# Four pair slots for the up weights and two for the down weights, in a hand-drawn memory map

**Trace summary.** The page is one execution under the profiler, slowest core; times in us unless marked ns, Lnnn a source line. Parts: engine busy times, 40 slices in busy tenths (PEclk is TensorE's granted clock), DMA queues, the critical chain, the costliest instruction groups (busy, mean ns, idle before and its releaser), DMA issues. The chain is left out here.

```text
span 1183.8 us, 12090 instructions
## 1 busy us (share of the span) xinstructions
PE 1029.1 (87%) x4496; PEld 527.8 (45%) x4496; DVE 392.4 (33%) x1179; ACT 219.4 (19%) x523; POOL 124.2 (10%) x104
## 2 busy tenths in 40 slices
PE   6999999898998887776999789999889997778677
PEld 4355555466443333336455445654664433333222
DVE  1022236474111111114366454554731111111116
ACT  4121221122111110110333532221121110100100
POOL 0000000001111111112233210000011111111100
PEclk9999999996999989997999979998879998888987
DMA  9600014039999999949400027000389999999643
GB/s 329 262 1 1 1 62 172 1 112 371 392 420 420 420 419 420 421 173 319 165 3 3 4 110 299 19 18 19 126 353 416 419 419 420 422 420 418 274 162 145
DMA packets 66459, 276.73 MB, mean 234 GB/s; under 512 B 18931, under 2 KB 22996, under 8 KB 39969
## 3 DMA queue, kind: packets, MB, share of 16 engines
q1 hardware_dynamic: 50528, 252.99, 53.0%
q0 software_dynamic: 9856, 17.91, 4.0%
q10 hardware_dynamic: 6016, 5.06, 1.4%
HBM read 269.02 MB, written 24.72 MB: 248 GB/s over the span
## 5 line engine op out<-in xcount | busy, mean ns | idle before, releaser
L1884 PE MATMUL bank<-l_more,l_e_xT 128*64 128x512 f32 x640 | 153.2, 633 | 33.7 <-issue 33.7
L1884 PE MATMUL bank<-shared,l_e_xT 128*64 128x512 f32 x416 | 100.3, 638 | 23.0 <-issue 10.8
L1968 DVE TENSOR_TENSOR l_e_hid<-l_e_sil,bank 128x256 f32<-128x256 f32 x33 | 13.9, 421 | 317.7 <-ACT l_e_sil L1948 317.7
L689 PE MATMUL bank<-shared,m_xT 128*128 128x512 f32 x256 | 112.7, 595 | 1.5 <-ACT m_xp L497 1.5
L1884 PEld LDWEIGHTS bank<-l_more,l_e_xT 128*64 128x64 f32 x640 | 56.2, 146 | 129.1 <-issue 129.1
L1948 ACT ACTIVATE l_e_sil<-bank 128x256 f32<-128x256 f32 x33 | 12.7, 384 | 410.7 <-PE bank L1884 410.7
L1182 PE MATMUL bank<-shared 128*128 128x512 f32 (+1 forms) x192 | 80.9, 576 | 6.2 <-ACT shared L944 6.2
L1977 DVE COPY l_e_y<-bank 128x512 f32<-128x512 f32 x66 | 45.7, 692 | 107.4 <-PE bank L1897 107.4
L1897 PE MATMUL bank<-l_more,l_e_hidT 128*64 128x512 f32 x320 | 73.1, 597 | 7.8 <-DVE l_e_hidT L1972 7.8
L1884 PEld LDWEIGHTS bank<-shared,l_e_xT 128*64 128x64 f32 x416 | 35.4, 147 | 86.2 <-issue 86.2
L689 PEld LDWEIGHTS bank<-shared,m_xT 128*128 128x128 f32 x256 | 47.6, 190 | 58.0 <-issue 56.2
(11 more groups left out here) (342 smaller groups left out, 1206.2 us busy)
## 6 DMA issues: line engine op xcount, KB each, us to landing
l_more<-in_expert_w SPq DMA_DIRECT2D x120, 1024.0 KB, 26.3
shared<-in_expert_w SPq DMA_DIRECT2D x78, 1024.0 KB, 24.1
shared<-in_w_in_even SPq DMA_DIRECT2D x4, 2048.0 KB, 21.7
m_wo<-in_w_out_even SPq DMA_DIRECT2D x1, 4096.0 KB, 27.9
x_rows<-x_tok SPq DMA_DIRECT2D x8, 512.0 KB, 2.6
shared<-in_w_in_odd SPq DMA_DIRECT2D x2, 2048.0 KB, 20.7
m1a_wo<-in_w_out_odd SPq DMA_DIRECT2D x1, 4096.0 KB, 13.3
c_y<-y_rows SPq DMA_DIRECT2D x4, 1024.0 KB, 9.8
```

The source lines that it names most:

```text
L689: mm = T.matmul(bank[c % 2][0:n, :], xT[:, k, t * P:t * P + n], w[c][:, k, :], start=(k == 0), stop=(k == KT - 1))
L1884: mm = T.matmul(UP_PS[SLOTS * c:SLOTS * (c + 1), :], xT[:, k, SLOTS * c:SLOTS * (c + 1)], W.w13(places[c])[:, :, k, :], start=(k == 0), st ...
```

**Starting point.**

| what | value |
|---|---|
| median of three runs | 1189.23 us (1183.91 to 1190.36) |
| the profiled execution, its time and its span | 1185.7 us, 1183.8 us |
| TensorE matmul busy | 1029.1 us, 87% of the span |
| VectorE, ScalarE, GpSimd busy | 33%, 19%, 10% |
| expert weights, 198 transfers of 1,024 KB | median 24.1 and 26.3 us from issue to landing |
| gathers of token rows, 32 | median 8.4 us from issue to landing |
| last product of the expert stage, layer 0 and layer 1 | starts at 526.71 and 1134.98 us |
| read and written | 276.73 MB by DMA |

**Computes.**

```python
def hier_moe(h, wg, bg, we, be, w1, w3, w2):
    ...
    y = grouped_experts(x, eid, gate, w1, w3, w2)
    ...
# inside grouped_experts, for the rows of one expert e:
    hid = jax.nn.silu(xb @ w1[e]) * (xb @ w3[e])     # w1, w3: 1024 x 256
    y = (hid @ w2[e]).astype(jnp.float32)            # w2: 256 x 1024
```

**Change tried.** Tiles get addresses by hand: one region for four slots of a pair's up weights, one for two slots of a pair's down weights, and the rest for everything else; the mixers' tiles are laid over slots that are not loaded yet. The mixer now loads the up weights of pairs 0 and 1. The routing stage loads the down weights of pairs 0 and 1 and the up weights of pairs 2 and 3. In the expert stage each reload of up weights goes four pairs ahead and each reload of down weights two pairs ahead. The load of the routing's constant table moves to a later place in the mixer, and the clearing of the gather buffer waits for the routing's logits.

```diff
-NBUF = 6
+SLOT13, SLOT2 = 4, 2
+W13, W2 = 2 * KT * 2 * DE, 2 * 2 * DM
+MAP = {"ident": 0, "gates": 128, "x_tok": 144, "first": 5264, "second": 5264 + SLOT13 * W13, "rest": 5264 + SLOT13 * W13 + SLOT2 * W2, "end": 53214}
...
+    def w13(self, pair, c):
+        return self.S.slot13[pair % SLOT13][:, c, :].rearrange("p (i k n) -> p i k n", i=2, k=KT)
+    def w2(self, pair, c):
+        return self.S.slot2[pair % SLOT2][:, c, :].rearrange("p (f n) -> p f n", f=2)
+    def load13(self, sp, pair, experts=None):
+        for c in range(2):
+            e = 2 * pair + c if experts is None else experts[c]
+            for i, name in enumerate(("expert_w1", "expert_w3")):
+                sp.dma_start(self.w13(pair, c)[:, i, :, :], ...).then_inc(self.in13[pair % SLOT13], 16)
...
 # both mixers
-            W.load_first(sp, range(2))
+            W.load13(sp, 0)
+            W.load13(sp, 1)
...
 # routing stage
-                W.load_first(sp, range(2, NBUF - 1))
+                W.load2(sp, 0)
+                W.load2(sp, 1)
+                W.load13(sp, 2)
+                W.load13(sp, 3)
             def _(pool):
+                pool.wait_ge(R.ready, NT)
                 nc.gpsimd.memset(xg[:], 0.0).then_inc(xg_zero, 1)
...
 # expert stage
-                for j in range(2):
-                    sp.wait_ge(xg_in[j], 16)
-                W.load_first(sp, [NBUF - 1])
-                for b in range(NBUF // 2, PEELED):
-                    done = b - NBUF // 2 + 1
-                    sp.wait_ge(h_ps, done)
-                    for c in range(2):
-                        W.load13(sp, 2 * b + c, place(2 * b + c))
-                    sp.wait_ge(y_ps, done)
-                    for c in range(2):
-                        W.load2(sp, 2 * b + c, place(2 * b + c))
+                for b in range(SLOT13, PEELED):
+                    sp.wait_ge(h_ps, b - SLOT13 + 1)
+                    W.load13(sp, b)
+                    sp.wait_ge(y_ps, b - SLOT13 + 1)
+                    W.load2(sp, b - SLOT13 + SLOT2)
+                for b in range(PEELED - SLOT13 + SLOT2, PEELED):
+                    sp.wait_ge(y_ps, b - SLOT2 + 1)
+                    W.load2(sp, b)
...
+                    up_done = sp.value_load(need[0:1, bass.ds(b, 1)], min_val=1, max_val=NPAIR)
+                    down_done = sp.value_load(need[0:1, bass.ds(b + (MAXB - PAIRS), 1)], min_val=1, max_val=NPAIR)
+                    sp.wait_ge(h_ps, up_done)
+                    W.load13(sp, PEELED, e)
+                    sp.wait_ge(y_ps, down_done)
+                    W.load2(sp, PEELED, e)
```

More of the change, by code:

```diff
@@ L112, in __call__, with __init__, rest @@
         return self.tile[:, at:at + width]
+class Span:
+    def __init__(self, nc, prefix, first, last):
+        self.nc, self.prefix, self.at, self.last = nc, prefix, first, last
+    def __call__(self, name, shape, dt=F32):
+        size = -(-int(np.prod(shape[1:])) // 8) * 8
+        assert self.at + size <= self.last, (name, self.at, size, self.last)
+        tile = self.nc.alloc_sbuf_tensor_at(self.prefix + name, shape, dt, offset=SBUF + 4 * self.at)
+        self.at += size
+        return tile[:]
+def rest(nc, prefix, first, last=None):
+    return Span(nc, prefix, MAP["rest"] + first, MAP["end"] if last is None else MAP["rest"] + last)
 class Stage(ExitStack):
@@ L149 @@
 class Weights(Stage):
-    W13, W2 = KT * 2 * DE, 2 * DM
     def __init__(self, nc, S, layer):
         super().__init__(nc, f"w{layer}_")
[L159 to L191, removed]
+        self.S, self.layer = S, layer
+        self.in13 = [self.sem(f"in13_{j}") for j in range(SLOT13)]
+        self.in2 = [self.sem(f"in2_{j}") for j in range(SLOT2)]
+    def w13(self, pair, c):
+        return self.S.slot13[pair % SLOT13][:, c, :].rearrange("p (i k n) -> p i k n", i=2, k=KT)
+    def w2(self, pair, c):
+        return self.S.slot2[pair % SLOT2][:, c, :].rearrange("p (f n) -> p f n", f=2)
@@ new lines, in load13, with load2 @@
+    def load13(self, sp, pair, experts=None):
+        for c in range(2):
+            e = 2 * pair + c if experts is None else experts[c]
+            for i, name in enumerate(("expert_w1", "expert_w3")):
+                sp.dma_start(self.w13(pair, c)[:, i, :, :], self.S.d[name][self.layer, bass.ds(e, 1), :, :].rearrange("e (p k) n -> p (e k) n", k=KT)).then_inc(self.in13[pair % SLOT13], 16)
+    def load2(self, sp, pair, experts=None):
+        for c in range(2):
+            e = 2 * pair + c if experts is None else experts[c]
+            sp.dma_start(self.w2(pair, c), self.S.d["expert_w2"][self.layer, bass.ds(e, 1), :, :].rearrange("e (p f) n -> p (e f) n", f=2)).then_inc(self.in2[pair % SLOT2], 16)
@@ L200 @@
 class Logits:
-    FIRST = 2 * (Weights.W13 + Weights.W2)
     def __init__(self, nc, S, W, order, banks):
         self.nc, self.S, self.W, self.order, self.banks = nc, S, W, order, banks
[L206 to L210, removed]
-        self.first, self.width = S.places["group route"]
-        self.bias = part[:, at:at + NG + NE]
-        self.table = part[:, at + NG + NE:at + NG + NE + self.width]
-        self.loaded, self.turned, self.copied, self.ready = (W.sem("logits_" + x) for x in ("loaded", "turned", "copied", "ready"))
+        prefix = f"lg{W.layer}_"
+        self.first, self.width = S.places["group route"]
+        self.ring = rest(nc, prefix, 0)("ring", [P, 2, KT, P])
+        self.table = rest(nc, prefix, TABLE, ROUTER)("table", [P, self.width])
+        small = rest(nc, prefix, ROUTER, INDEX)
+        self.wr, self.bias = small("wr", [P, KT, NG + NE]), small("bias", [P, NG + NE])
+        self.loaded, self.tabled, self.turned, self.copied, self.ready = (W.sem("logits_" + x) for x in ("loaded", "tabled", "turned", "copied", "ready"))
     def load(self, sp):
@@ L221, in load, with load_table @@
         sp.dma_start(self.bias[:, NG:], self.S.d["router_expert_b"][layer:layer + 1, :].to_broadcast([P, NE])).then_inc(self.tabled, 16)
-        sp.dma_start(self.table, self.S.d["constants"][:, self.first:self.first + self.width]).then_inc(self.tabled, 16)
+    def load_table(self, sp):
+        sp.dma_start(self.table[:], self.S.d["constants"][:, self.first:self.first + self.width]).then_inc(self.tabled, 16)
     def constant(self, name):
@@ L357, in even_mixer @@
     with Stage(nc, "m0_") as ctx:
-        sb, sem = ctx.sb, ctx.sem
-        C = Constants(nc, ctx, S, "even", "m0_const")
-        w = [S.shared[:, c * KT * 512:(c + 1) * KT * 512].rearrange("p (k n) -> p k n", k=KT) for c in range(4)]
+        sem, A = ctx.sem, MAP["first"]
+        sb = Span(nc, "m0_", A, A + 2 * W13)
+        w = [sb(f"w{c}", [P, KT, 512]) for c in range(4)]
+        wo = Span(nc, "m0_", MAP["second"], MAP["rest"])("wo", [P, KT, DM])
+        sb = rest(nc, "m0_", 6136)
         wg = sb("wg", [P, KT, 32])
-        wo = sb("wo", [P, KT, DM])
-        xT = sb("xT", [P, KT, TOK])
         wgu = sb("wgu", [P, GH * GK])
@@ L367, in even_mixer @@
         one_row = sb("one_row", [1, TOK // 2])
[L368 to L375, removed]
+        sb = rest(nc, "m0_", 0)
         xp = sb("xp", [P, 4, 512])
         hist = xp[0:15, 3, :]
+        v = sb("v", [P, 3, VW])
+        mixT = sb("mixT", [P, 4, P])
+        sq = mixT
+        C = Constants(sb, S, "even", "const")
+        sb = Span(nc, "m0_", A + 2 * W13, A + 3 * W13)
+        qk = sb("qk", [P, 3, QK])
+        r = sb("r", [P, 3, VW])
         la = sb("la", [P, NT, 256])
@@ L388, in even_mixer @@
         sT = sb("sT", [P, GH, P])
+        co = sb("co", [P, VW])
+        er = co
+        sb = Span(nc, "m0_", A + 3 * W13, A + 4 * W13)
+        xT = sb("xT", [P, KT, TOK])
+        ln = RowNorm(nc, sb, sem, "mix", 2)
+        pw = sb("pw", [P, 4, P])
+        state = sb("state", [P, 2, 2, GV])
+        state_s = sb("state_s", [P, 2, 2, GV])
+        pscale = sb("pscale", [P, 4])
+        gn = sb("gn", [P, 1])
         ssq = sb("ssq", [P, GH])
         rs, rh, rq = sb("rs", [P, GH]), sb("rh", [P, GH]), sb("rq", [P, GH])
[L391 to L395, removed]
         def cat(j):
@@ L434, in _ @@
             for j, t in enumerate(ORDER):
+                if j == 3:
+                    sp.wait_ge(p_c, NT)
+                    R.load_table(sp)
                 sp.wait_ge(ln.done, j + 1)
@@ L833, in odd_mixer @@
     with Stage(nc, "m1_") as ctx:
-        sb = ctx.sb
+        front, late, back = (Span(nc, "m1_", MAP["first"] + i * W13, MAP["first"] + (i + 2) * W13) for i in (0, 2, 4))
+        sb = late
+        back.last = MAP["end"]
         qT = sb("qT", [P, MH, TOK])
@@ L841, in odd_mixer @@
         with Stage(nc, "m1w_") as wc, ExitStack() as inner:
-            w = [S.shared[:, KT * FIRST[c]:KT * (FIRST[c] + FW[c])].rearrange("p (k n) -> p k n", k=KT) for c in range(3)]
-            at = KT * (FIRST[2] + FW[2])
-            xT = S.shared[:, at:at + KT * TOK].rearrange("p (k n) -> p k n", k=KT)
+            w = [front(f"w{c}", [P, KT, FW[c]]) for c in range(3)]
```

(98 more changed lines are left out.)

23 lines of the change are left out of this document (9 added, 14 removed).

**Predicted.** The weight stream, not TensorE, was taken to bound the expert stage. Per layer, -5 + 2.5 + 5 made layer 0 about 2 us slower, layer 1 about -1; forecast 1190 us, range 1178 to 1202.

**After the run.** Slower: a run takes 1.1% more time than it did.

The changed kernel took 1203.07 us (median of four runs, 1199.34 to 1204.02) against 1188.69 us (1183.91 to 1190.36) of the kernel before: 1.0111 times as long, 95% interval 1.0067 to 1.0155. A later repeat of the same kernel, ten runs, gave 1197.3 us (1192.0 to 1203.99) and a ratio of 1.0054 [1.0024, 1.0085]. So it is slower, by 0.5% to 1.1%; the median of all fourteen runs is 1198.6 us, 9 to 10 us more than before.

What follows compares the result with a forecast made beforehand.

Steps and rivals of the forecast that it cites:

- two transfers fewer in the stream: Expert stage: the mixer fetches eight transfers instead of six, taking two per layer out of the weight stream; 5.0 us gained per layer.
- a late first gather: Start of the expert stage: the first gather lands among more weight traffic; 2 to 3 us allowed, 2.5 us in the sum.
- the end of the stage: End of the expert stage: TensorE finishes later after the last byte, losing 3 to 7 us; 5 us in layer 0's sum.
- the weight stream sets the pace: Expert stage: a pair's six transfers need 15.1 us at 418 GB/s, while TensorE with data at hand needs 12.67 us.
- the work left at the end: Expert stage's end: ten transfers (25 us, 29 with gathers) follow pair 12's down weights, while TensorE has 41.7 us to do.
- its price in layer 0: Layer 0's end: TensorE finishes 13 to 17 us after the last byte instead of about 10, losing 3 to 7 us.
- the start, where I had allowed 2 to 3 us: Routing stage: twelve transfers issued instead of nine delay the first gather by 2 to 3 us; the pause moves but stays.
- layer 1, taken as 1 us faster: Layer 1: about -1 us, since the seventeenth pair still waits for its slot and 7.99 us of loading.
- The slower case that was named: Both layers: three tail pairs' up products take 8.78 instead of 7.07 us, start slips 3 us each; 1203 us.

**Why the prediction was right or wrong.**

The forecast was 1190 us, no change, in a range of 1178 to 1202 us. The four runs gave 1203.07 us, just outside; ten later runs gave 1197.3 us, inside. In both sets the kernel is slower, which had been given a chance of 0.32, and no change 0.45.

**Main cause.** The order and the time of the weight loads made the kernel slower, not the memory map. With the map and all mixers of the change but three up slots and three down slots, and the last two early loads held back until the first gathers had landed, the kernel took 1183.8 us, against 1188.6 us of the kernel before in the same comparison and 1197 to 1203 us of the change. The expert part of both layers, from the first weight load of the routing stage to the last down products, took 549.8 us before, 559.1 and 558.3 us in two profiles of the change, and 544.9 us with that ring. Holding the four loads of pair 3's up weights back until the gathers had landed gave back 8.3 us of it, putting the reload of the down weights ahead of that of the up weights 4.5 us, both 13.7 us.

**The sum, layer by layer.** The forecast took 5 us off each layer for two transfers fewer in the stream and added 2.5 us for a late first gather; 5 us more for the end of the stage made layer 0 2 us slower, and layer 1 was put at 1 us faster, which leaves 1.5 us for the end there. Measured were 3.1 and 6.3 us slower, in the repeat 2.8 and 5.7 us. How that splits is an estimate. In the 60 us from the routing stage's first load the DMA engines moved 31 GB/s less than before in layer 0 (340 against 371) and 24 GB/s less in layer 1 (349 against 373); at 418 GB/s that is 4.4 and 3.4 us of stream for the start. With the 5 us as forecast, 3.7 and 7.9 us are left for the end. So layer 0 came out near its forecast by luck, with a start put too low and an end put too high, and most of the miss is the end of layer 1.

**Right: the weight stream sets the pace.** In the steady part the DMA engines move 418 GB/s before and 419 GB/s after, and TensorE waits about as long, 53.7 us for weights ahead of the down products where it had been some 55 us ahead of the up products. (For 44.4 us of those 55 the profile names no releaser; in the ring of three and three the same wait, 55.9 us, is put down to the weights in full.)

**Right: the work left at the end. Too high: its price in layer 0.** The forecast said that after the late down weights of pair 12 TensorE still had 41.7 us of work. From the start of these products to the start of pair 15's down products it took 37.6 us in layer 0 (537.65 - 500.08) and 39.3 us in layer 1 (1131.12 - 1091.86), and 3.65 us to their end: 41.2 and 42.9 us. The forecast let layer 0 end 13 to 17 us after the last weights had landed, where it was 10 us before, and put the loss at 5 us. It ended 12.2 us after them, where it was 9.2 us before: 3.0 us. With the down reload first it was 10.0 us, with both edits 8.0 us.

**Wrong: the start, where I had allowed 2 to 3 us.** The term was mis-sized. The first two gathers of layer 0 landed 9.8 us after their issue instead of 6.8 us (medians), with twelve weight transfers issued ahead of them instead of nine. That much was in the sum. But TensorE then waited 1.35 us for the gather in layer 0 and 1.11 us in layer 1, where before it did not wait. In layer 0 its granted clock was 0.50 in the small products ahead of that, and before it was no higher than 0.55 there; but over the first up products it was 1.00 before in both layers and is 0.76 and 0.73 now, and they took 9.23 us in layer 0 and 9.71 us in layer 1 instead of 7.09 us in both. The two go together in all profiles: in the six layers with a wait of 1.02 us or more for the gather the first up products took 8.78 to 9.71 us, in the ten with no wait or one of 0.53 us 7.09 us.

The first reload hangs on their end: it came 41.6 us after the routing stage's first load instead of 36.8 us, by when the twelve transfers were through, and from 300 to 315 us the stream ran at 158 GB/s. With the four transfers held back until the gathers had landed, the first up products were back at 7.09 us and the first 60 us at 379 and 378 GB/s; the two layers took 4.8 and 3.5 us less than the mean of the two profiles of the change. So most of what had been counted as a gain, two transfers fewer in the stream and 5 us per layer, was spent there. Nor did the other kernels get all of it: with both edits, and with the ring of three and three, the two layers together gained 4.8 and 4.9 us against the kernel before, not 10.

The page "DMA: Bandwidth & Descriptors" of the Trainium skill, section "Queues, rings and completion order", says that a DMA engine takes turns between the queues that have work for it. The trace agrees: the first gather, on GpSimd's queue, landed at 299.85 us, ahead of the last two of the twelve weight transfers that SyncE had issued before it (302.9 and 305.4 us). How late the gathers land goes with what was issued ahead of them: 9.8 us with twelve transfers, 4.3 us with eight. On the clock, "TensorE: Matmul & The Clock Gate", Part 1, in the Trainium skill says that "the default state is throttled, and activity releases the throttle". The trace agrees: the products behind the wait ran slow, and those of the next pair took 7.07 us again.

**Wrong: layer 1, taken as 1 us faster.** It lost 6.3 us (291.9 against 285.6 us), layer 0 3.1 us. I had reasoned that the seventeenth pair waits for its slot anyway. But its load is issued when the up products of pair 15 end, so a delay of pair 15 goes straight through: from that end to the last down products it took 24.7 us before (1134.98 - 1110.24) and 24.7 us after (1153.80 - 1129.13). Also, before, layer 1 did not wait for the weights of pair 15 at all, so it had no slack that could hide a later end. The order of the reloads is the larger part of what made pair 15 late: with the down reload first layer 1 took 288.5 us, although the start of its stream was slower still (314 GB/s), and with both edits 284.4 us.

**The slower case that was named** came to 1203 us, the time of the first four runs, but not by its mechanism. It needed up products of 8.78 us in the last three pairs. They took 7.07 us there; the low clock came at the start, and in down products that had waited. Nor do its terms add up to 1203 us: 10.3 us for the tail and 3 us for the start in place of 2.5 us bring the forecast of 1190 to 1201 us. That the number fits is luck.

**Not the cause.** The waits that the change adds for ScalarE and GpSimd, put into the kernel before alone, gave 1187.8 us, 1.0005 [0.9976, 1.0034] of before. Outside the two stretches the two profiles of the unedited change were 9.1 and 9.9 us longer than the kernel before; with the same mixer code this was 3.9 us with the ring of three and three, 5.9 us with pair 3 held back, and nothing in the other two. In the medians of ten runs little of it shows: against the kernel before, the repeat, pair 3 held back, the down reload first, both edits and the ring of three and three moved by 7.6, 2.9, 4.6, -4.1 and -4.8 us, and their expert parts by 8.5, 0.6, 4.4, -4.8 and -4.9 us. Whether a part of the first four runs' 1203.07 us is owed to more than chance there stays open.

**What to carry to other kernels.**

Loading more ahead of time is a gain only while something keeps the queue filled behind it: look for what triggers the first reload, and for the small transfer (here a gather) that this trigger hangs on, and keep the bulk stream short until the small one has landed. When slots of different depth share one queue, the reload with the shorter lead belongs first, since in a stream that sets the pace every load waits for all that was issued before it; but see what that order does to the first reload, which here came 4.4 us later with it. And a load that hangs on the end of the stage's work passes every delay on in full, so "it waits anyway" is no slack.

**What the runs showed of the hardware.**

The clock of TensorE was low in stretches that differ from run to run with the same code ahead of them. In the first mixer the first wide projection began at 22.45 us in the change with the reloads turned round, whose granted clock from 16 to 23 us was 1.00, and at 27.46 us in the first profile of the change, where it was 0.50. In the repeat of the change it began at 28.83 us; there the clock is on record only from 28.7 us on. And a stretch in which TensorE is never idle can have a low clock, too. Here are the same 16 products in the change, and behind it in the kernel with both edits, same mixer code (start, us):

```profile
121.39 9.46 PE L697 MATMUL bank<-m_w,m_xT 128*128 128x512 f32 x16
```

```profile
115.86 7.13 PE L697 MATMUL bank<-m_w,m_xT 128*128 128x512 f32 x16
```

Their granted clock was 0.75 in the one and 1.00 in the other, TensorE was busy throughout both, and in both the products just ahead of them had 32 rows or 32 columns. From the first wide projection to the end of the last one this mixer took 148.2 us in the one and 144.9 us in the other.

Where a wait stands also decides which products run slow. With the waits ahead of the up products a 128x512 product took 633 to 638 ns there and 597 ns in the down products; with the waits ahead of the down products it took 606 and 704 ns. The groups of products in the changed kernel:

```profile
L1896 PE MATMUL bank<-first,l_e_xT 128*64 128x512 f32 x1056 | 239.4, 606 | 9.6 <-DMA first<-in_expert_w 8.0
L1909 PE MATMUL bank<-second,l_e_hidT 128*64 128x512 f32 x528 | 146.2, 704 | 57.2 <-DMA second<-in_expert_w 53.7
```

The sum of the two rows is 385.6 us; before it was 374.1 us (153.2 + 100.3 + 73.1 + 47.5). How much of that is hidden in the wait for the stream is not measured. It costs where it delays a reload, as at the start, and where no wait for weights follows: the down products of pair 12 took 5.35 us in layer 1 and 3.65 us in layer 0, and the three pairs behind them ran without a wait (7.04 to 7.07 us for the up products, 3.65 us for the down products).
